# A two-layer hybrid decoder on eight cores: opening order, memory heads, pool slots, norm sums and last tile rearranged

## The diff under test

- Opening: GpSimd waits for x part 0 in place of part 1 ahead of the first weights; it issues only 12 first, and the next four come as a step of their own (`rel`) behind P0's third convolution item. The first item goes chunk by chunk for two projections, and whole for the other two.
- `mem_norm` stands behind P1's second convolution item, and makes the multiplies of layer 0 only; those of layer 1 are a step `kvm` at attention item 5.
- Layer 1's four memory heads stand behind convolution steps j = 4 to 7 of block 0.
- The tables of slots for pooling and merge are changed; the samples' pool states go to slots 12 and 13, which attention used last.
- `late`: the first piece stands ahead of attention item 0 in the plan; on TensorE its sum is issued between the two query and the two gate projections of that item (`inside`). Each later piece comes one item earlier, and behind `attC`.
- Block 3's output goes P0, P1a, P1b, S0, with P1a and P1b 256 columns each; a sum stands behind j = 1 of the next part, multiplies and store behind j = 3, and for P1b and S0 all at the end.

```diff
-POOL_E, POOL_G, POOL_M, POOL_S = ((12, 13), (7, 8)), ((0, 1), (9, 10)), (6, 11), (2, 3)
-POOL_SE = (4, 5)
+POOL_E, POOL_G, POOL_M, POOL_S = ((0, 6), (1, 9)), ((7, 8), (2, 3)), (10, 11), (4, 5)
+POOL_SE = (12, 13)
-ACC_SLOTS, SG_SLOTS = (0, 1, 4, 5, 2, 3), (12, 13, 6, 7)
+ACC_SLOTS, SG_SLOTS = (0, 5, 4, 10, 8, 1), (12, 13, 6, 7)
+P1a, P1b = Tile("P", 512, 256, 1), Tile("P", 768, 256, 1)
...
-        P.add("kvn", banks=1, pe=1, act=4, dve=16)
+        P.add("kvn", banks=1, pe=1, act=4, dve=8)
...
-        sg = (J + 3 * l) % 4
+        sg = J
...
+            if t is P0 and j == FIRST - 1:
+                P.add("rel", blocks=RING - 4 * FIRST)
             if t is P1:
                 free(first_w[j], st)
-    mem_norm()
+                if j == FIRST - 2:
+                    mem_norm()
+
+    def last_out(t, j, outs):
+
+        prev = {P1a: P0, P1b: P1a, S0: P1b}.get(t)
+        if j == 7:
+            nsq(t, outs[t.col], "S" if t is S0 else "aA%d" % (t.col // 512))
+        if prev and j == (7 if t is S0 else 1):
+            nsum(prev, "aA%d" % (prev.col // 512))
+        if prev and j == (7 if t is S0 else 3):
+            fin = nmul(prev, None, outs[prev.col], True)
+            store_y(prev, 1, [fin] * 2)
+        if t is S0 and j == 7:
+            nsum(S0, "S")
+            store_y(S0, 1, [nmul(S0, None, outs[1024], True)] * 2)
...
+                if k == 0 and late:
+                    late.pop(0)()
                 st = P.add("attA", banks=4, pe=4, act=4, dve=2, l=l, hh=hh, t=t, w=w_of[hh])
...
+                if c:
+                    att_C(k - 2, c)
                 if late:
                     late.pop(0)()
-                if c:
-                    att_C(k - 2, c)
-                if bno == 0 and k % 2:
-                    kv_head(1, k // 2)
+                if bno == 0 and k == 5:
+                    P.add("kvm", dve=8)
...
             free(w, st)
+            if bno == 0 and j >= 4:
+                kv_head(1, j - 4)
...
-        for t in tiles:
+        for t in (P0, P1a, P1b, S0) if bno == 3 else tiles:
...
-                nsum(P1, "aA1")
+                nsum(P1, "aA1", inside=True)
...
                     if f["by_chunk"]:
-                            for q in range(4):
+                            for q in range(2):
...
-                    else:
-                        for q, (e, v) in enumerate(frees):
+                    for q, (e, v) in enumerate(frees):
+                        if q >= 2 or not f["by_chunk"]:
                             project(st, bank(st, q, e, at[e] + v)[:, 0:n], f["w"][q]).then_inc(mine, 1)
...
                 elif k == "attA":
                     n = f["t"].n
                     for q in range(4):
+                        if q == 2 and inside:
+                            sums(inside.pop())
...
                     if issued == 0:
-                        w.wait_ge(dsem["open0_1"], 16)
+                        w.wait_ge(dsem["open0_0"], 16)
...
-            weights(RING)
+            weights(4 * FIRST)
+            released = 4 * FIRST - RING
```

More of the change, by code:

```diff
@@ L186, in nsq, with nsum @@
         sq_parts[t.col] = (sq_parts[t.col] if lo else []) + [st]
-    def nsum(t, sq):
-        st = P.add("nsum", banks=1, pe=1, act=2, t=t, sq=sq, parts=sq_parts[t.col])
+    def nsum(t, sq, inside=False):
+        st = P.add("nsum", banks=1, pe=1, act=2, t=t, sq=sq, parts=sq_parts[t.col], inside=inside)
         sum_of[t.col] = st
         if sq in ("aA0", "aA1"):
-            P.take(st, "rs", R_SLOTS[t.col // 512])
+            P.take(st, "rs", 11 if t is P1b else R_SLOTS[t.col // 512])
     def nmul(t, l, x_of, final=False, lo=0, hi=KC):
@@ L452, in make_plan @@
                 nl = 1 - l
[L453 to L462, removed]
-                        nmul(S0, nl, x_s)
+                if t is P0 and j == 1 and bno:
+                    x_s = xin[1024] if bno == 1 else outs[1024]
+                    nsq(S0, x_s, "S")
+                    nsum(S0, "S")
+                    nmul(S0, nl, x_s)
                 if t is P0 and j == 7:
@@ L688, in project, with sums @@
                 return ins_
+            def sums(st):
+                t, n, parts = st.f["t"], st.f["t"].n, st.f["parts"]
+                b = bank(st, 0, "act", st.at["act"] + 1)
+                w.wait_ge(consts, 1)
+                for c in range(KC):
+                    q = parts[c // 4 if len(parts) == 2 else 0]
+                    w.wait_ge(sem[("nsq", "act")], q.at["act"] + c - q.f["lo"] + 1 if t.kind == "P" else q.end("act"))
+                    i = pe.matmul(b[:, 0:n], ones_m[:, :], sq_of(st.f["sq"], c, t), start=(c == 0), stop=(c == KC - 1))
+                i.then_inc(sem[("nsum", "pe")], 1)
+            inside = []
             for st in P.steps:
@@ L711, in _ @@
                 elif k == "nsum":
-                    t, n, parts = f["t"], f["t"].n, f["parts"]
-                    b = bank(st, 0, "act", at["act"] + 1)
-                    w.wait_ge(consts, 1)
-                    for c in range(KC):
-                        q = parts[c // 4 if len(parts) == 2 else 0]
-                        w.wait_ge(sem[("nsq", "act")], q.at["act"] + c - q.f["lo"] + 1 if t.kind == "P" else q.end("act"))
-                        i = pe.matmul(b[:, 0:n], ones_m[:, :], sq_of(f["sq"], c, n), start=(c == 0), stop=(c == KC - 1))
-                    i.then_inc(mine, 1)
+                    if f["inside"]:
+                        inside.append(st)
+                    else:
+                        sums(st)
                 elif k == "sq":
@@ L771, in _ @@
                     if f["by_chunk"]:
-                        b = [bank(st, q, e, at[e] + v)[:, 0:n] for q, (e, v) in enumerate(frees)]
+                        b = [bank(st, q, e, at[e] + v)[:, 0:n] for q, (e, v) in enumerate(frees[0:2])]
                         h = h_parts(t, st)
                         for kc in range(KC):
-                            for q in range(4):
+                            for q in range(2):
                                 w.wait_ge(*w_landed(f["w"][q]))
@@ L843, in _ @@
                     w.wait_ge(*w_landed(f["w"]))
-                    last = [s for s in of["merge"] if s.no < st.no and s.f["t"] is t][-1]
+                    last = [s for s in of["merge"] if s.no < st.no and s.f["t"] is (P1 if t in (P1a, P1b) else t)][-1]
                     w.wait_ge(sem[("merge", "dve")], last.end("dve"))
@@ L1166, in _ @@
                     xv = xT[:, f["j"], t.col:t.col + n]
-                    w.wait_ge(dsem["x%d" % t.col], st.dma.get("x%d" % t.col, 0))
+                    key = "x512" if t in (P1a, P1b) else "x%d" % t.col
+                    w.wait_ge(dsem[key], st.dma.get(key, 0))
                     w.wait_ge(sem[("out", "pe")], at["pe"] + 1)
```

36 lines of the change are left out of this document (18 added, 18 removed).

## The program it belongs to

```python
h = rmsnorm(x, norm_g[l])
hc, bc, cc, gc, hp, gp, q, ga, mc, mp, ma = split(h @ w_in[l])   # 11 parts of 1024
u = cc * hc                                  # gated short convolution, 3 taps
conv_br = (bc * conv3(u, state_conv) * silu(gc)) @ w_br_conv
mixed = windowed_means(hp, state_pool) - hp  # windows 2, 4, 8, 16 by group
pool_br = ((mixed @ pool_w) * pool_scale * silu(gp)) @ w_br_pool
p = softmax(q @ k.T / 16)                    # 4 heads, 256 memory positions
att_br = ((p @ v) * silu(ga)) @ w_br_att
merged = sigmoid(mc)*conv_br + sigmoid(mp)*pool_br + sigmoid(ma)*att_br
x = x + merged @ w_out[l]
...
y = rmsnorm(x, final_norm_g)
```

## Where the time went without the edit

| | |
|---|---|
| time, median of 3 runs | 2039.37 us (2039.28 to 2267.02) |
| the profiled execution | 2041.58 us |
| its longest span (core 5), shortest span (core 7) | 2040.0 us, 2024.4 us |
| TensorE busy | 1929.4 us, 95% of the span |
| VectorE, ScalarE, GpSimd busy | 1008.7 us (49%), 616.1 us (30%), 381.1 us (19%) |
| DMA queues: GpSimd's, SyncE's | 169.91 MB, 31.49 MB |
| landing of a block of w_in, of w_kv, from issue (median) | 5.8 us, 9.5 us |

### Profiler output for the unedited kernel

The page is one execution under the profiler, slowest core; times in us unless marked ns, Lnnn a source line. Parts: engine busy times, 40 slices in busy tenths (PEclk is TensorE's granted clock), DMA queues, the critical chain, the costliest instruction groups (busy, mean ns, idle before and its releaser), DMA issues.

```text
span 2040.0 us, 35386 instructions; the slowest of 8 cores (2024.4 to 2040.0 us)
## 1 busy us (share of the span) xinstructions
PE 1929.4 (95%) x11968; PEld 946.2 (46%) x11968; DVE 1008.7 (49%) x1861; ACT 616.1 (30%) x1272; POOL 381.1 (19%) x900
## 2 busy tenths in 40 slices
PE   5798999999999999999989997999999999899997
PEld 2355444444444444444444553444444555444443
DVE  2544556333456565333556664633345566463335
ACT  2354223111453122112473222311135422231112
POOL 1121122111111222111111232211111222221100
PEclk9899999999999999999998998999999999899999
DMA  8667834645334435547568877744454687765432
GB/s 180 96 116 112 125 55 77 108 73 81 54 49 76 81 60 98 81 75 139 99 134 198 147 127 135 115 76 73 73 96 70 105 144 122 147 110 78 70 48 88
DMA packets 111405, 203.65 MB, mean 100 GB/s; under 512 B 17152, under 2 KB 26112, under 8 KB 111104
## 3 DMA queue, kind: packets, MB, share of 16 engines
q0 software_dynamic: 85248, 169.91, 51.9%
q1 hardware_dynamic: 25984, 31.49, 5.4%
HBM read 357.45 MB, written 15.21 MB: 183 GB/s over the span
## 4 chain that ended last, share of the span: by engine, by line
PE 82%; DMA 7%; DVE 4%; issue 2%; ACT 2%; POOL 1%; DVEq 0%; SPq 0%; ACTq 0%; POOLq 0%
PE bank L687 54%; PE bank L678 27%; DMA wring<-w_kv 2%; DMA wring<-w_in 2%; DMA o_pls<-st_p 1%; DMA xT<-x_p 1%; PE bank L718 1%; DVE hT L1005 1%; DMA o_cvs<-cvSo 1%; DVE scr L1079 1%; DVE xT L1005 1%; POOL wring L1188 1%; PE bank L819 0%; DMA scr<-st_p 0%; PE bank L778 0%
## 5 line engine op out<-in xcount | busy, mean ns | idle before, releaser
L687 PE MATMUL bank<-hT,wring 128*128 128x512 bf16 (+1 forms) x6976 | 1321.2, 344 | 31.2 <-DVE scr L1051 9.3
L687 PEld LDWEIGHTS bank<-hT,wring 128*128 128x128 bf16 x6976 | 589.3, 98 | 684.7 <-issue 57.9
L1188 POOL DMA_DIRECT2D wring<-w_in x352 | 187.8, 548 | 739.2 <-PE bank L678 517.0
L969 ACT ACTIVATE scr<-bank 128x512 f32<-128x512 f32 (+1 forms) x240 | 125.4, 523 | 555.0 <-PE bank L687 555.0
L1157 DVE TENSOR_TENSOR scr<-bank,scr 128x512 f32<-128x512 f32 x160 | 95.6, 597 | 277.9 <-PE bank L678 275.6
L678 PE MATMUL bank<-mgR,wring 128*128 128x512 bf16 (+2 forms) x768 | 133.4, 333 | 8.1 <-DVE mgR L990 5.9
L678 PE MATMUL bank<-aP,wring 128*128 128x512 bf16 (+1 forms) x640 | 127.3, 342 | 2.8 <-DVE aP L1112 2.8
L678 PE MATMUL bank<-aC,wring 128*128 128x512 bf16 (+1 forms) x640 | 127.3, 342 | 0.9 <-DVE aP L1112 0.9
L678 PE MATMUL bank<-aA,wring 128*128 128x512 bf16 (+1 forms) x640 | 127.3, 342 | 0.0
L1155 DVE TENSOR_TENSOR scr<-bank,scr 128x512 f32<-128x512 f32 (+1 forms) x80 | 47.7, 597 | 152.8 <-PE bank L678 149.0
L678 PEld LDWEIGHTS bank<-mgR,wring 128*128 128x128 bf16 x768 | 66.7, 99 | 72.1 <-issue 9.2
(11 more groups left out here) (129 smaller groups left out, 1618.2 us busy)
## 6 DMA issues: line engine op xcount, KB each, us to landing
wring<-w_in POOLq DMA_DIRECT2D x352, 256.0 KB, 5.8
mgR<-ck POOLq DMA_DIRECT2D x32, 512.0 KB, 7.9
mgR<-cv POOLq DMA_DIRECT2D x32, 512.0 KB, 7.9
wring<-w_kv POOLq DMA_DIRECT2D x32, 256.0 KB, 9.5
wring<-w_bc POOLq DMA_DIRECT2D x32, 256.0 KB, 4.9
wring<-w_bp POOLq DMA_DIRECT2D x32, 256.0 KB, 5.3
wring<-w_ba POOLq DMA_DIRECT2D x32, 256.0 KB, 5.0
wring<-w_o POOLq DMA_DIRECT2D x32, 256.0 KB, 4.5
```

The source lines that it names most:

```text
L687: ins_ = pe.matmul(out, wgt(block_no, kc), hT[:, kc, t.col:t.col + t.n], start=(kc == 0), stop=(kc == KC - 1))
L969: a.activation(out=sg[:, 0:n], in_=bk(st, 0)[:, 0:n], func=AF.Sigmoid).then_inc(mine, 1)
L1188: g.dma_start(out=wring[:, issued % RING, 0:src.shape[1]], in_=src).then_inc(dsem["W%d" % (issued % RING)], 16)
```

## Timing with the edit

The edit saved 1.9% of the run time.

The changed kernel took **2003.70 us** (median of 5 runs, 2001.45 to 2094.87) against 2039.37 (median of 5, 2039.17 to 2267.02): 35.7 us less, ratio 0.9814 with a 95% interval of 0.9800 to 0.9827. That is 1.9% faster: clear of noise, but short of the 2% that the prediction asks for. (Ratios are of undisturbed runs only; medians and highest times take in disturbed ones, without which the changed kernel's median is 2002.7.) The forecast was 1996, its range 1980 to 2010.

What follows compares the result with a forecast made beforehand. The slowest core's span bounds it, with TensorE nearly always busy and losing time at nameable waits. Common gains of 29.6 us plus each core's weight waits leave core 2 longest at 1997.2; less 0.6 gives 1996 us, range 1980 to 2010.

Steps and rivals of the forecast that it cites:

- Opening: Opening, gates and first item: zeros come sooner, second tile restarts at 48.2 against 58.77 on core 5; 10 us gained.
- rival (d): Opening: x and weights share the engines evenly, x parts come 3 us late; 1998 us; chance 0.09.
- Memory norm: Norm sum moved ahead of the third item, its chain runs beside that item's 32 matmuls; 7.4 us gained.
- Memory heads: Layer 1's memory heads moved from block 0's attention into its convolution: 20.6 (core 5), 11.3 (core 2), 9.1 us (core 0).
- rival (e): The four convolution steps with memory heads become weight-bound, so slower; 2045 us or more; chance 0.04.
- Attention starts: Norm sums inside the first attention item: hT stall gone, net 2.5 us per block, 8.5 in three blocks.
- Rival (b): Attention starts give nothing, the wait only moves from hT to the queries; 2007.5 us; chance 0.18.
- rival (c): Waits at the attention starts vanish wholly, 15 us more come back; 1981 us; chance 0.06.
- Block 2's late pieces: Block 2's stores of the last output: pieces one item earlier, behind the attention product; half the loss returns, 3 us.
- States: Sample states: loads stay behind a small store in SyncE's in-order queue; gain 0, the 19.9 us wait stays.
- Rival (a): State loads do come earlier and the two stalls shrink to little; 1976 us; chance 0.07.
- Tail: Last tile in two parts, sample tile last: shorter final chain against a squares wait of some 3.5; 0.7 us gained.

Runs made afterwards that it cites:

- Run 8: Changed kernel with the opening's gates and four-bank first item of before, memory norm left where the change put it; 2016.72 us in the profiled run.
- Run 6: Changed kernel without the wait of the first twelve weight blocks for x part 0; 2016.60 us in one run.
- run 5: Changed kernel with layer 1's four memory heads and their multiplies back in block 0's attention; 2015.31 us, ratio 0.9874.
- run 10: Changed kernel with the next half tile's squares ahead of the sum and multiplies in each late piece of block 2; 1996.03 us in one run.
- Run 3: Changed kernel with the state stores of blocks 2 and 3 behind all loads of pool states in SyncE's order; 1977.87 us, ratio 0.9694.
- run 1: Changed kernel with the store of the first column part P1a counting on a semaphore of its own; 2001.09 us, ratio 0.9805.
- run 4: Changed kernel with pool state loads ahead of the state stores and the pool and merge slot tables of before; best run 1976.02, ratio 0.9729.
- run 7: Changed kernel with late pieces one item later again and the norm sum behind the first attention item; 2019.41 us, ratio 0.9890.
- run 9: Changed kernel with the samples' old convolution states loaded at the block's start instead of behind its attention; 2002.75 us, ratio 0.9819.
- the kernel of all: Changed kernel with pool state loads before state stores, old convolution states loaded at block start, squares first in late pieces, last output as before; 1961.18 us.

## Afterwards

### Why the prediction was right or wrong

The time lies 7.7 us above the forecast: 5.4 because core 2's span is 2002.6 and not 1997.2; 1.7 because the median lies 1.1 above the longest span of the profiled execution, where I put it 0.6 below; the rest is rounding.

That it lies so near is in part luck. On core 2 the opening, the memory heads and the attention of blocks 1 and 3 gave 9.5 more than forecast, and 15 went elsewhere: 5.2 up to block 2's merge, 3.9 in the tail, 2.9 ahead of block 2, and 3 in smaller amounts.

**Opening: right in mechanism, 2 us too small.** On core 5, the core it was worked out for, 11.3 against 10. The term of 1.5 for x that shares with the weights was 1.2 on core 5, where hT went from 16.74 to 17.95, and between -0.4 and 0.8 on the other cores. Run 8, with the old gate, has hT within 0.7 us of the changed kernel's on every core, now earlier and now later: no cost of the earlier gate can be told from scatter. The Trainium skill's "DMA: Bandwidth & Descriptors" (Queues, rings and completion order) has each engine go round the queues by packet. Run 6 agrees with it where the queues meet (454 packets of one to 462 of the other, last section). Behind the gate on part 0 they hardly met: between 8 and 12 us core 5 ran 544 packets of x's queue and 55 of the weights', so rival (d) and its 1998 fell.

**Memory norm: right** (7.4; measured 7.8), with 1.00 left for the squares and nothing for the multiplies. No run takes this piece back alone; the rows show it.

**Memory heads: right, by core** (9.1, 11.3, 20.6; measured 9.8, 13.2, 22.0). No weights are waited for in the convolution, so rival (e) fell too. The 1 us left aside was not needed. In run 5 the same cores lose 13.6, 8.5 and 13.7, so the amounts by core belong to the execution that they were read from; what holds is the mean of some 12.

**Attention starts: right, and two fifths too small.** 2.5 a block; measured 4.1 and 4.2. The wait ahead of the first scores (0.8 in the sum) did not come; the one ahead of the second is 1.18 and not 1.9; hT's is gone. Rival (b), nothing, fell; rival (c), all of some 5 a block, is nearer than my 2.5, but one wait stays.

**Block 2's late pieces: the sum was right** (5.5 with the norm; measured 5.2), and the reason that half comes back was right in place: ScalarE's queue ahead of the sample item. What holds it is not its table load, as I wrote, but squares whose wait names VectorE's last multiplies (L902); run 10 takes that away and gains 6.6 on average.

**States: right.** 0 predicted; TensorE's wait on core 2 was 22.1 before and 23.8 after. Run 3 shows the reason given, the order of SyncE's queue, by taking it away. Rival (a)'s price of 20 was a little low: some 25.

**Tail: this is the step that failed.** I forecast 0.7 gained, with bounds of -4 and 4; the mean is 5.2 lost, outside of them. The wait for squares was counted as 3.5 and is 1.88. What I left out is the wait for x ahead of every addition (L1169 before, L1195 after); it stands in the changed kernel and not among the lines of the diff above: `st.dma.get(key, 0)` with the key `x512` for both parts. The store of P1a raises that count while P1b's additions are still to come; run 1 takes that away. The sign that I had named, a wait near 3 us within the last output tile, did come (3.25 on core 2), but for this store and not for the squares. I had asked of each wait which engine it holds, but not what else counts on its semaphore. The sample tile at the very end was the second omission: its chain comes behind P1b's multiplies instead of beside them.

**Two places that I had at nothing.** At the end of block 1 cores 2 and 3 lose 2.9 and 2.8, because x of half 1 lands late (last section); in runs 3, 4, 6, 7, 9 and 10 these two cores get 1.9 to 2.9 of it back, though those runs leave this load alone, so the loss comes and goes with the execution. Between block 2's attention and its merge the cores lose 2.0 on average, core 1 7.9. There the load of old convolution states stalls core 1's TensorE for 8.2 us, and the copy of old pool states holds the loads 18.1 us on core 2, where it was 15.8 before; but core 1 gets most of the 7.9 back in runs that change neither (listed under run 9), so sizes on one core are those of one execution. Both are transfers on SyncE's queue; I had looked at that queue in one place only.

### What to carry to other kernels

A buffer that is free earlier is worth nothing while the instruction that fills it stands behind a slow one in an in-order queue: read the queue's timeline first, then the buffer tables. When a tile is cut in parts, go through every semaphore that the whole tile had: a store of one part must not raise the count on which another part's additions wait. Of a piece that is moved on an in-order engine, put the work that depends on nothing new ahead of the work that waits.

### What was not expected of the hardware

**A load that all cores make landed later in the changed kernel.** At the end of block 1 each core loads 4 MB of x. On core 2 it is 21.9 us before from SyncE's issue of the first half to ScalarE's first squares of it, and 31.1 in the changed kernel. Before, the eight cores' issues were spread over 16.1 us, each counted from its core's first instruction, and the mean was 21.8; in the changed kernel they were spread over 2.8, and the mean was 26.9 (22.8 to 31.1 by core). So the change, which took away waits that differed by core, may have slowed this load by bringing the cores into step. The other runs speak only weakly for it. With the heads back in attention (run 5) the spread was 8.3 and the mean 23.8, in the kernel of all 1.3 and 28.8; but run 9 had 2.0 and 24.5, run 10 had 2.4 and 24.0, and over all runs with a spread below 5 the means lie between 24.0 and 28.8. Run 5's is hardly below these. No trace tells whether the cores' first instructions fall together, and no run moved the cores apart and nothing else: that the cores slow each other is not shown. The Trainium skill's "HBM Reference" (Specifications (TRN2)) has two cores share a memory's bandwidth; no run here tells whether that is what shows.

**Two queues took turns packet for packet, and x still went at less than half its pace.** With no gate (run 6), SyncE's queue (q1, x) and GpSimd's (q0, weights) ran side by side; core 0 between 12 and 20 us (packets, MB, share of the 16 engines):

```profile
q0 software_dynamic: 462, 0.84, 60.8%
q1 hardware_dynamic: 454, 0.88, 45.0%
```

On each of the eight cores the two counts lie within 3% of each other. But x's 0.88 MB in 8 us are 110 GB/s, where before, with no weights beside it, its queue moved 273 on core 0 between 8 and 12 us: 0.4 of it. A part of x came every 5 to 6 us, where before three came between 8.00 and 13.27, about 1.8 each. The rows show in part why: the weights' packets took 61% of the engines' time and x's 45%. So here an even share of the packets was not half the pace that the load had alone.
